# Five extra 128 x 128 products ahead of each query slab but the first, in an eight-core transformer layer

### What does this kernel compute?

```python
def peer_ffn(hx, wq, subkeys, u_tab, v_tab):
    ...
    q = (hf @ wq).reshape(t, PEER_HEADS, 2, PEER_QDIM // 2)      # wq: 2048 x 2048
    sc = jnp.einsum('thcd,hckd->thck', q, subkeys).astype(jnp.float32)
    v1, i1 = lax.top_k(sc[:, :, 0], PEER_TOPK)
    v2, i2 = lax.top_k(sc[:, :, 1], PEER_TOPK)
    ...
    top_s, pos = lax.top_k(cand, PEER_TOPK)
    eidx = jnp.take_along_axis(cidx, pos, axis=-1)
    gates = jax.nn.softmax(top_s, axis=-1)
    ...
        pre = jnp.einsum('td,tkd->tk', xb, u_tab[ib])            # 16 rows a head and token, 2048 wide
        act = jax.nn.gelu(pre, approximate=False) * gb
        return jnp.einsum('tk,tkd->td', act, v_tab[ib])
```

### Which lines change?

Ahead of each query slab from the second of stage 0 to the third of stage 1, ten slabs, TensorE is given five products of the 128 x 128 tile of ones with itself, 50 in all. They wait for nothing, and their result is read by nobody: in stage 0 they write bank 4 of PSUM, in stage 1 bank 7, each being the bank that the other stage gathers its queries in. The last five slabs of stage 1 have none ahead of them.

```diff
-            def keep_busy(times):
+            def keep_busy(times, bank=7):
 
                 for _ in range(times):
-                    pe.matmul(ps[:, 7, 0:P], ones[:, :], ones[:, :], start=True, stop=True)
+                    pe.matmul(ps[:, bank, 0:P], ones[:, :], ones[:, :], start=True, stop=True)
...
             def peer_queries(stage, slabs):
                 for v in slabs:
+                    if (stage, v) > (0, 0) and (stage, v) < (1, 3):
+                        keep_busy(5, (4, 7)[stage])
                     own_slab((7, 4)[stage], WQ + stage * NC // 2 + v, h_t, v)
```

### Where does the old version spend its time?

The page is one execution under the profiler, slowest core; times in us unless marked ns, Lnnn a source line. Parts: engine busy times, 40 slices in busy tenths (PEclk is TensorE's granted clock), DMA queues, the critical chain, the costliest instruction groups (busy, mean ns, idle before and its releaser), DMA issues.

```text
span 429.7 us, 9019 instructions; the slowest of 8 cores (426.3 to 429.7 us)
## 1 busy us (share of the span) xinstructions
PE 368.7 (86%) x3856; PEld 252.8 (59%) x3856; DVE 166.5 (39%) x418; ACT 107.4 (25%) x217; POOL 70.5 (16%) x83
## 2 busy tenths in 40 slices
PE   5999999999998999764756672887989999999993
PEld 5877777778557668611223251766866767666630
DVE  3748452225342133010302550894724434343411
ACT  2223004000253010000001212466653333333310
POOL 0003000000000000000100265213224444444000
PEclk8899999999999999967666886799899999999999
DMA  7999999999999999999999999999999999999991
GB/s 236 319 349 348 361 340 345 348 346 343 349 340 345 332 338 352 345 342 352 334 345 345 313 350 323 341 345 336 338 339 341 330 341 339 329 329 340 331 318 58
DMA packets 16526, 141.75 MB, mean 330 GB/s; under 512 B 3153, under 2 KB 3699, under 8 KB 4343
## 3 DMA queue, kind: packets, MB, share of 16 engines
q1 hardware_dynamic: 6718, 82.23, 55.6%
q0 software_dynamic: 9472, 57.80, 39.9%
q10 hardware_dynamic: 296, 1.14, 0.8%
HBM read 150.21 MB, written 0.26 MB: 350 GB/s over the span
## 4 chain that ended last, share of the span: by engine, by line
PE 65%; DMA 23%; DVE 6%; ACT 2%; another core or an unknown queue 1%; issue 1%; SPq 0%; DVEq 0%; POOLq 0%; ACTq 0%
PE ps L668 17%; DMA ring<-in_weights 17%; PE ps L1006 12%; PE ps L655 6%; DMA ring<-in_v_tab,swapped 6%; PE ps L1018 6%; PE ps L1101 4%; PE ps L909 4%; PE ps L887 3%; PE ps L1027 2%; PE ps L812 1%; PE ps L802 1%; DVE first L1515 1%; PE ps L692 1%
## 5 line engine op out<-in xcount | busy, mean ns | idle before, releaser
L668 PE MATMUL ps<-xg,ring 128*128 128x256 f32 x320 | 74.1, 392 | 3.7 <-DMA ring<-in_weights 3.7
L668 PEld LDWEIGHTS ps<-xg,ring 128*128 128x128 f32 x320 | 61.8, 196 | 15.8 <-DMA ring<-in_weights 4.1
L1006 PEld LDWEIGHTS ps<-consts,ring 128*128 128x128 f32 x480 | 56.3, 149 | 24.1 <-issue 16.3
L1006 PE MATMUL ps<-consts,ring 128*128 128x128 f32 x480 | 65.5, 291 | 4.8 <-ACT conv L596 2.8
L655 PE MATMUL ps<-ring,uq 128*32 128x256 f32 x256 | 22.9, 520 | 13.3 <-DMA ring<-in_weights 12.5
L596 ACT ACTIVATE vx<-ps 128x512 f32<-128x512 f32 x44 | 24.8, 600 | 29.8 <-PE ps L1006 27.0
L451 POOL DMA_INDIRECT ring<-in_u_tab,wanted x26 | 25.7, 989 | 39.4 <-PE ps L1006 18.7
L1101 PE MATMUL ps<-ring,vx 128*32 128x512 f32 x224 | 29.3, 603 | 2.4 <-DMA ring<-in_v_tab,swapped 2.4
L430 POOL IOTA rs_row<- 128x128 f32 x1 | 0.2, 233 | 169.0 <-DVE uq L1452 169.0
L596 ACT ACTIVATE conv<-ps 128x512 f32<-128x512 f32 x42 | 23.7, 600 | 16.7 <-PE ps L1006 16.4
L1577 DVE COPY conv<-ps 128x512 f32<-128x512 f32 x22 | 15.2, 692 | 31.2 <-PE ps L1006 30.0
(11 more groups left out here) (334 smaller groups left out, 443.2 us busy)
## 6 DMA issues: line engine op xcount, KB each, us to landing
ring<-in_weights SPq DMA_DIRECT2D x37, 2048.0 KB, 32.7
ring<-in_x_t SPq DMA_DIRECT2D x4, 512.0 KB, 9.4
ring<-in_weights SPq DMA_DIRECT2D x2, 1024.0 KB, 11.5
conv<-in_subkeys ACTq DMA_DIRECT2D x1, 1024.0 KB, 14.5
ring<-in_u_tab,wanted POOLq DMA_INDIRECT x26
ring<-in_v_tab,swapped POOLq DMA_INDIRECT x21
hops<-uq POOLq DMA_DIRECT2D x8, 32.0 KB, 9.9
out<-vx SPq DMA_DIRECT2D x2, 128.0 KB, 1.8
```

The costliest lines, as they stand in the source:

```text
L668: last = pe.matmul(ps[:, m % 2, 0:W], slab(n)[:, c * P:(c + 1) * P], xg[:, c, :], start=(c == 0), stop=(c == NC - 1))
L1006: last = pe.transpose(ps[:, turn_bank(4 * at + q), i * P:(i + 1) * P], row(m)[:, c * P:(c + 1) * P], ident)
```

### How fast was the old version?

| what | value |
|---|---|
| time, median of the runs | 432.73 us |
| the profiled execution, its own time | 431.51 us |
| span of the slowest core (core 1) | 429.7 us |
| spans of the eight cores | 426.3 to 429.7 us |
| PE busy | 368.7 us (86%) |
| PE weight loads busy | 252.8 us (59%) |
| DVE, ACT, POOL busy | 166.5, 107.4, 70.5 us |
| moved by DMA | 141.75 MB, mean 330 GB/s |

### Faster or slower?

Slower: a run takes 0.68% more time than it did.

With the change the kernel took 435.51 us (median; 433.19 to 437.99) against 432.73 us before: a ratio of 1.0068, with a 95% interval of 1.0036 to 1.0100. It is slower, by a little. The profiled execution took 437.99 us.

A forecast was written before the change was run, and what follows sets the result against it. The prediction took the transfers, not TensorE, to bound the kernel where the change acts. With nothing removed from the path and 0 to 2 us lost between weights and gathers, it forecast 433.2 us, between 429.5 and 439.

The forecast's parts named there:

- the sum: For the whole kernel: nothing removed from the path, 0 to 2 us lost between query weights and gathers, giving 433.2 us.
- The transfers bound the kernel, not TensorE: From 216 to 231 us, DMA engines busy all the time at 341 GB/s, TensorE busy 8.59 of 15 us at clock 0.65.
- Five products cost 1.9 us at the full clock: Each group ahead of a query slab takes about 1.9 us, from thirteen products taking 4.90 us at the program's start.
- Stage 0 ends 4 us later, first gather near 247 us: Stage 0 ends near 234.5 us instead of 230.5; the first gather starts near 247 us instead of 243.09.
- The handover loses 0 to 2 us: Between query weights and gathers: queued weights fill the engines until about 249 us, then gathers follow; 0 to 2 us lost.
- The queue at the end takes up the lateness of TensorE: In the loop over tiles TensorE is some 4 us later; the 26 us of queue at the end absorb that.
- this way to slower: Half clock in stage 0: its end over 15 us later, DMA idle some 10 us, 443 us; over 2% slower 0.07.

### Why the prediction held, and where its steps were off

The forecast was 433.2 us, with 0 to 2 us lost in the handover from the query weights to the gathers of table rows. Measured were 435.51 us and a ratio of 1.0068 (1.0036 to 1.0100). The time lies within the range, but by luck in part: what made the kernel slower, two cores that came late, stands nowhere in the sum.

**The main cause.** The added 0.7% comes from two cores that reach the query slabs late, where the groups of five products start the first gather too late to keep the DMA engines busy. On these cores the granted clock was 0.86 from 20 to 140 us, and they began stage 0, the first eight query slabs, at 219.0 and 219.6 us, the others at 208.7 to 210.6. On an on-time core the groups stand where TensorE would wait for weights: one such core ended stage 0 at 231.2 us against 230.5 before. A late core has few waits left, so there the groups come on top. In a kernel with only a late start, two cores that began their first slab at 220.91 and 222.43 us began their first gather at 242.38 and 242.32 us. With the change, the two late cores began their first slab at 220.40 and 221.53 us and their first gather at 251.63 and 253.49 us. By then the weights had run out, and the DMA engines stood still for 4.3 and 3.6 us. A late start made on purpose gave 0.9982 by itself and 1.0086 with the products; the change measured again, with no core late in its trace, gave 1.0012 (0.9981 to 1.0044).

How much of the 0.7% is the products' own is not known. The DMA engines of the two late cores had stood still for another 3.0 and 3.6 us between 180 and 200 us, ahead of the first of the fifty products.

**The transfers bound the kernel, not TensorE: right on most cores.** With the change TensorE became busy for 15.00 of 15 us and its clock rose from 0.65 to 0.96, and the six on-time cores still ended at a median of 426.35 us against 427.2 for all eight before. The faster clock and the fuller engine bought nothing that shows in the time of the kernel.

**Five products cost 1.9 us at the full clock: mis-sized.** They took 1.3 to 1.4 us, and the first group of a core, wholly or partly at the half level, 1.9 to 2.5 us. The price came from the thirteen products at the start of the program, 4.90 us. The window of their time says 1.00 for the clock, but the records of that line say otherwise. Weight loads of the products on core 1 of the kernel before (min/median/max in ns), then on core 7 of the changed one:

```profile
L785 PEld LDWEIGHTS ps<-ones x26: 192/333/337, 1.1 to 5.6; 128*128 128x128 f32 x26
```

```profile
L785 PEld LDWEIGHTS ps<-ones x126: 186/192/338, 1.1 to 248.6; 128*128 128x128 f32 x126
```

The median of the first thirteen products is 333 ns a load, that of all in the changed kernel 192 ns: most of the first ones ran at the half level, and I took them for products at the full one.

**Stage 0 ends 4 us later, first gather near 247 us: forecast too late for the on-time cores, too early for the late ones.** On the six on-time cores the first gather started at 243.2 to 244.8 us, against 241.5 to 244.7 us on the eight before, about 1 us later by their means (243.9 and 242.9). The price of the groups is the reason. Stage 0 took 20.1 us on core 1 (211.09 to 231.20) where the forecast had 22.9: the seven groups took some 10.3 us and not 13.3, while the slabs took 9.8 us, much as forecast.

**The handover loses 0 to 2 us: right on the on-time cores.** From 245 to 250 us their DMA engines stood still for 0.2 to 1.3 us, on the late cores for 3.6 and 4.3 us in two such windows.

**The queue at the end takes up the lateness of TensorE: right, within a bound that the prediction named but gave to another cause.** With the change, one core issued its last gather at 383.6 us and another at 395.4 us, and they spanned 426.2 and 426.4 us. The bound is the moment when the queued weights run out. With ten products in a group the first row numbers came at 248.0 to 251.6 us, the DMA share fell to 0.02 in five microseconds, and the kernel took 1.0148 times as long. The prediction had seen this way to slower and tied it to a clock that stays at half inside stage 0. It came by a core that arrives late instead, which the trace of before could not show: none of its cores was late.

**What stays open.** What lowers the clock early, and whether the products have a part in it. The nine executions of the first measurement of the change all had cores 6 and 7 at 0.905 to 0.925 over the span, and the clocks of the kernel before are on record for one execution of its own, where no core was late. Low clocks come without the products too: the kernel before showed 0.81 on two and on four cores in two later traces. Whether they come more often with them is open. On one chip a pair of cores had a mean clock below 0.91 in 21 of 22 executions with the change against 20 of 36 without products in the stages; on another it was 8 of 27 against 20 of 36. A clock well below 1.00 before 140 us was seen in one trace only, with the change in it. Whether the kernel before would have had late cores there too, and what it would have lost by them, was not measured.

### What carries over to other kernels?

Where the DMA engines are busy without a gap, as here, do not expect a gain from a higher clock of TensorE; look at what still depends on its time, here the first gather, and at how long the queued transfers last. Filler between pieces of work is free only while the engine would wait anyway: judge it on the latest core, not on the page of a typical one. Take the price of a filler from records at a known clock level, by the duration of single loads, and not from a group that starts at the half level. Read the clocks of all executions, and not of the traced one alone, before you say that a change leaves them as they were.

### What did the runs show of the hardware?

Pairs of cores had a granted clock near 0.81, between the two levels of 1.2 and 2.4 GHz, for a hundred microseconds and more while they were busy: cores 2 and 3 in one execution of the kernel before, 4 to 7 in another, 6 and 7 in those of two more kernels. The start of it differed by execution: mostly near 260 us, once near 140 us (cores 6 and 7 of the late start with the products, 0.81 from 140 to 180 us). At 0.81, sixteen transposes in the loop mostly took 2.33 us instead of 2.00. The Trainium skill, "TensorE: Matmul & The Clock Gate", section "Seeing it yourself", tells of a peak-current limiter that puts a whole die at 13/16 of the clock when three of its cores run dense matmuls; the level agrees with 0.81 here, but mostly two cores of a die had it and not all four, and there the measurement decides.

At 0.81 TensorE was busy for 119.08 us of the 120 from 290 to 410 us, and at 0.99 to 1.00, in the first trace of the kernel before, for 111.8 to 115.6 us; the DMA share was 0.99 to 1.00 either way. That such a core comes to be bound by TensorE there is likely, but not shown. The last gathers of such cores of the kernel before started at 398.3 to 401.3 us, against 383.0 to 398.8 us on eight cores at 1.00, and the cores spanned 430.0 to 433.0 us.
